# Triangular inverse of a chunked scan from 64-wide diagonal blocks, five iterations and two products for the off-diagonal block

## What was changed

The 128 x 128 matrix is split in diagonal blocks of 64 and one off-diagonal block. T and N are the two halves of the partitions: T is the half in whose rows the off-diagonal block of the result lies, N the other. Both diagonal blocks go through five iterations, as products of 64 x 64 on the diagonal quarters of the array (8 matmuls for 4 heads, where 4 of 128 x 128 were), in half a bank each for E and X. VectorE and ScalarE then read 256 columns an iteration instead of 512. Afterwards two products build the off-diagonal block (HP, then PHP, the latter together with a product by the identity that brings the diagonal block of T into the same bank). GpSimd prepares M in one buffer and two start blocks of 64, clears Rb once a layer, and copies the block of N into Rb; ScalarE copies the half of T.

```diff
@@ -670,29 +676,45 @@
 
             def g_inverse(l, s_, d):
 
+
                 k = (l, s_, d)
-                P, ps = Pm[s_ % 2][d], BB[d]
-                w.wait_ge(*pool_gdn.at(*("P0",) + k))
+                P, H, T, N = Pm[s_ % 2][d], N0[s_ % 2][d], TB[d], NB[d]
+                w.wait_ge(*pool_gdn.at(*("M",) + k))
                 if s_ >= 1:
-                    w.wait_ge(*act_gdn.at("P", 5, l, s_ - 1, d))
+                    w.wait_ge(*act_gdn.at("R", l, s_ - 1, d))
                 for h in range(4):
-                    x = pe.transpose(out=ps[:, h * 128:(h + 1) * 128], in_=P[:, h, :], identity=identf[:])
+                    x = pe.transpose(out=BB[d][:, h * 128:(h + 1) * 128], in_=Mf[d][:, h, :], identity=identf[:])
                 x.then_inc(*pe_gdn.up(("PT",) + k))
                 yield True
-                for it in range(6):
+                for it in range(5):
                     if it == 0:
+                        w.wait_ge(*pool_gdn.at(*("P0",) + k))
                         w.wait_ge(*dve_gdn.at(*("N0",) + k))
+                        w.wait_ge(*act_gdn.at(*("HT",) + k))
                     else:
                         w.wait_ge(*act_gdn.at(*("P", it - 1) + k))
                     for h in range(4):
-                        x = pe.matmul(out=ps[:, h * 128:(h + 1) * 128], lhsT=P[:, h, :], rhs=N0[d][:, h, :], start=True, stop=True)
+                        for b in halves:
+                            x = pe.matmul(out=LO[d][b, h, :], lhsT=P[b, h, :], rhs=H[b, h, :], start=True, stop=True)
                     x.then_inc(*pe_gdn.up(("E", it) + k))
                     yield True
                     w.wait_ge(*dve_gdn.at(*("N", it) + k))
                     for h in range(4):
-                        x = pe.matmul(out=ps[:, h * 128:(h + 1) * 128], lhsT=N1[d][:, h, :], rhs=P[:, h, :], start=True, stop=True)
+                        for b in halves:
+                            x = pe.matmul(out=HI[d][b, h, :], lhsT=N1[d][b, h, :], rhs=P[b, h, :], start=True, stop=True)
                     x.then_inc(*pe_gdn.up(("X", it) + k))
                     yield True
+                w.wait_ge(*act_gdn.at(*("P", 4) + k))
+                for h in range(4):
+                    x = pe.matmul(out=HI[d][T, h, :], lhsT=HG[d][N, h, :], rhs=P[N, h, :], start=True, stop=True)
+                x.then_inc(*pe_gdn.up(("HP",) + k))
+                yield True
+                w.wait_ge(*dve_gdn.at(*("HP",) + k))
+                for h in range(4):
+                    pe.matmul(out=v4(BB[d])[T, h, T], lhsT=P[T, h, :], rhs=identf[T, T], start=True, stop=True)
+                    x = pe.matmul(out=v4(BB[d])[T, h, N], lhsT=P[T, h, :], rhs=HG[d][T, h, :], start=True, stop=True)
+                x.then_inc(*pe_gdn.up(("PHP",) + k))
+                yield True
 
             def g_scan(l, s_, d):
 
@@ -708,7 +730,8 @@
                 x.then_inc(*pe_gdn.up(("KS",) + k))
                 yield True
                 yield True
-                w.wait_ge(*act_gdn.at(*("P", 5) + k))
+                w.wait_ge(*act_gdn.at(*("R",) + k))
+                w.wait_ge(*pool_gdn.at(*("R",) + k))
                 w.wait_ge(*dve_gdn.at(*("x",) + k))
                 for h in range(4):
                     x = pe.matmul(out=CB[d][:, h * 128:(h + 1) * 128], lhsT=Rb[s_ % 2][d][:, h, :], rhs=xv[d][:, h, :], start=True, stop=True)
@@ -1017,17 +1040,21 @@
 
             def g_inverse(l, s_, d):
                 k = (l, s_, d)
-                P, ps = Pm[s_ % 2][d], BB[d]
-                yield True
-                for it in range(6):
+                T, N, R = TB[d], NB[d], Rb[s_ % 2][d]
+                w.wait_ge(*pe_gdn.at(*("PT",) + k))
+                act.copy(out=HG[d][N, :, :], in_=v4(BB[d])[N, :, T]).then_inc(*act_gdn.up(("HT",) + k))
+                yield True
+                for it in range(5):
                     yield True
                     w.wait_ge(*pe_gdn.at(*("X", it) + k))
-                    if it == 5:
-                        if s_ >= 2:
-                            w.wait_ge(*pe_gdn.at("U", l, s_ - 2, d))
-                        P = Rb[s_ % 2][d]
-                    act.copy(out=P, in_=v4(ps)).then_inc(*act_gdn.up(("P", it) + k))
+                    act.copy(out=Pm[s_ % 2][d], in_=HI[d]).then_inc(*act_gdn.up(("P", it) + k))
                     yield True
+                yield True
+                w.wait_ge(*pe_gdn.at(*("PHP",) + k))
+                if s_ >= 2:
+                    w.wait_ge(*pe_gdn.at("U", l, s_ - 2, d))
+                act.copy(out=R[T, :, :], in_=v4(BB[d])[T, :, :]).then_inc(*act_gdn.up(("R",) + k))
+                yield True
 
             def g_scan(l, s_, d):
                 c, k = cd(s_, d), (l, s_, d)
@@ -1383,6 +1410,9 @@
             def m4(ap):
                 return ap.unsqueeze(1).to_broadcast([128, 4, 128])
 
+            def i4(b):
+                return identf[b, b].unsqueeze(1).to_broadcast([64, 4, 64])
+
             def g_decay(l, s_, d):
                 c, k = cd(s_, d), (l, s_, d)
                 D = Dk[d]
@@ -1409,15 +1439,21 @@
 
             def g_inverse(l, s_, d):
                 k = (l, s_, d)
-                ps = BB[d]
+                T, N, ps = TB[d], NB[d], v4(BB[d])
                 w.wait_ge(*pe_gdn.at(*("PT",) + k))
-                tt(N0[d], m4(twoI[:]), v4(ps), ALU.subtract).then_inc(*dve_gdn.up(("N0",) + k))
-                yield True
-                for it in range(6):
+                tt(Pm[s_ % 2][d][T, :, :], i4(T), ps[T, :, T], ALU.add)
+                w.wait_ge(*act_gdn.at(*("HT",) + k))
+                tt(N0[s_ % 2][d][N, :, :], i4(N), ps[N, :, N], ALU.subtract).then_inc(*dve_gdn.up(("N0",) + k))
+                yield True
+                for it in range(5):
                     w.wait_ge(*pe_gdn.at(*("E", it) + k))
-                    tt(N1[d], m4(twoI[:]), v4(ps), ALU.subtract).then_inc(*dve_gdn.up(("N", it) + k))
+                    tt(N1[d], twoI[:].unsqueeze(1).to_broadcast([128, 4, 64]), LO[d], ALU.subtract).then_inc(*dve_gdn.up(("N", it) + k))
                     yield True
                     yield True
+                w.wait_ge(*pe_gdn.at(*("HP",) + k))
+                dve.tensor_copy(out=HG[d][T, :, :], in_=HI[d][T, :, :]).then_inc(*dve_gdn.up(("HP",) + k))
+                yield True
+                yield True
 
             def g_scan(l, s_, d):
                 c, k = cd(s_, d), (l, s_, d)
...
@@ -1616,23 +1656,35 @@
                 pool.tensor_tensor(out=qg[s_ % 3][d], in0=qTb[:, :, cs_], in1=Ebc[d], op=ALU.mult)
                 pool.tensor_tensor(out=kg[s_ % 3][d], in0=kTb[:, :, cs_], in1=Ebc[d], op=ALU.mult).then_inc(*pool_gdn.up(("kg",) + k))
                 yield True
-                P = Pm[s_ % 2][d]
+                T, N = TB[d], NB[d]
                 w.wait_ge(*dve_gdn.at(*("Lk",) + k))
+                if s_ >= 1:
+                    w.wait_ge(*pe_gdn.at("PT", l, s_ - 1, d))
+                pool.tensor_tensor(out=Mf[d], in0=Dk[d], in1=b4(nbet[:, d, c, :]), op=ALU.mult).then_inc(*pool_gdn.up(("Mb",) + k))
+                w.wait_ge(*pool_gdn.now())
+                pool.tensor_tensor(out=Mf[d], in0=Mf[d], in1=m4(masks[:, 2 + d, :]), op=ALU.mult).then_inc(*pool_gdn.up(("M",) + k))
+                w.wait_ge(*pool_gdn.now())
                 if s_ >= 2:
-                    w.wait_ge(*act_gdn.at("P", 5, l, s_ - 2, d))
-                pool.tensor_tensor(out=P, in0=Dk[d], in1=b4(nbet[:, d, c, :]), op=ALU.mult).then_inc(*pool_gdn.up(("Mb",) + k))
+                    w.wait_ge(*pe_gdn.at("PHP", l, s_ - 2, d))
+                pool.tensor_tensor(out=N0[s_ % 2][d][T, :, :], in0=i4(T), in1=Mf[d][T, :, T], op=ALU.subtract).then_inc(*pool_gdn.up())
                 w.wait_ge(*pool_gdn.now())
-                pool.tensor_tensor(out=P, in0=P, in1=m4(masks[:, 2 + d, :]), op=ALU.mult).then_inc(*pool_gdn.up())
+                pool.tensor_tensor(out=Pm[s_ % 2][d][N, :, :], in0=i4(N), in1=Mf[d][N, :, N], op=ALU.add).then_inc(*pool_gdn.up(("P0",) + k))
                 w.wait_ge(*pool_gdn.now())
-                pool.tensor_tensor(out=P, in0=P, in1=m4(identf[:]), op=ALU.add).then_inc(*pool_gdn.up(("P0",) + k))
                 yield True
 
             def g_inverse(l, s_, d):
                 c, k = cd(s_, d), (l, s_, d)
                 if s_ >= 2:
                     w.wait_ge(*pe_gdn.at("DS", l, s_ - 2, d))
+                w.wait_ge(*pool_gdn.now())
                 pool.tensor_tensor(out=kp[s_ % 2][d], in0=ktok[:, c, :].rearrange("p (a b) -> p a b", a=4), in1=b4(ekl[:, d, c, :]),
                                    op=ALU.mult).then_inc(*pool_gdn.up(("kp",) + k))
+                yield True
+                N = NB[d]
+                w.wait_ge(*act_gdn.at(*("P", 4) + k))
+                w.wait_ge(*pool_gdn.now())
+                pool.tensor_copy(out=Rb[s_ % 2][d][N, :, N], in_=Pm[s_ % 2][d][N, :, :]).then_inc(*pool_gdn.up(("R",) + k))
+                w.wait_ge(*pool_gdn.now())
```

(26 more changed lines are left out.)

## The computation

```python
def _gdn_chunk(q, k, v, g, beta, s0):
    ...
    A = jnp.where(strict, jnp.einsum('nbhid,nbhjd->nbhij', kb, kc) * decay, 0.0)
    Tinv = lax.linalg.triangular_solve(A + eye, jnp.broadcast_to(eye, A.shape),
                                       left_side=True, lower=True, unit_diagonal=True)
    u = Tinv @ vb
    w = Tinv @ (kb * jnp.exp(gc)[..., None])

    def step(S, xs):
        qi, ki, ui, wi, gi, di = xs
        v_new = ui - wi @ S
        att = jnp.einsum('bhid,bhjd->bhij', qi, ki) * di
        o = (qi * jnp.exp(gi)[..., None]) @ S + att @ v_new
        gl = gi[..., -1:]
        S = S * jnp.exp(gl)[..., None] + jnp.einsum('bhcd,bhce->bhde', ki * jnp.exp(gl - gi)[..., None], v_new)
        return S, o
```

## The kernel as it stood

| what | value |
|---|---|
| time of the slowest core, median of 3 runs | 1729.16 us (1726.48 to 1729.43) |
| span of the profiled execution, slowest core | 1723.7 us (8 cores: 1715.8 to 1723.7) |
| TensorE busy | 1438.6 us (83%) |
| VectorE busy | 979.2 us (57%) |
| ScalarE busy | 715.2 us (41%) |
| GpSimd busy | 446.4 us (26%) |
| mean granted TensorE clock, by core | 0.949 to 0.954 |
| share of the chain that ended last: lines 693 and 688 of the inverse | 9% and 9% |

### Profiler output for the unedited kernel

How to read it: one execution, slowest core, us unless ns; L and a number is a source line. 1 busy time by engine, 2 the same in 40 slices (tenths; PEclk the granted TensorE clock), 3 DMA queues, 4 the chain that set the end, 5 groups by cost and what they waited for, 6 DMA issues and landing times.

```text
span 1723.7 us, 29185 instructions; the slowest of 8 cores (1715.8 to 1723.7 us)
## 1 busy us (share of the span) xinstructions
PE 1438.6 (83%) x10242; PEld 953.4 (55%) x10324; DVE 979.2 (57%) x1599; ACT 715.2 (41%) x1324; POOL 446.4 (26%) x504
## 2 busy tenths in 40 slices
PE   0776689989599999699977768898859999987998
PEld 0544233565498988544444532255638988873443
DVE  0467486255567677525553858814475677773456
ACT  3467685453233323222234778736413333332220
POOL 0134000242445354200001330013344354440000
PEclk9998899999799999799999989998979999998999
DMA  9900833611000000535506033063100000035542
GB/s 218 124 19 11 110 50 46 94 13 13 13 2 26 10 17 26 88 48 78 83 11 108 22 45 46 4 80 44 13 13 1 25 2 26 26 45 85 79 74 98
DMA packets 92414, 83.50 MB, mean 48 GB/s; under 512 B 8048, under 2 KB 85872, under 8 KB 92272
## 3 DMA queue, kind: packets, MB, share of 16 engines
q0 software_dynamic: 65728, 58.04, 24.7%
q1 hardware_dynamic: 26544, 23.59, 4.5%
HBM read 128.90 MB, written 10.75 MB: 81 GB/s over the span
## 4 chain that ended last, share of the span: by engine, by line
PE 64%; DVE 11%; ACT 9%; issue 9%; DMA 4%; POOL 3%; DVEq 0%; ACTq 0%; POOLq 0%
PE pp L693 9%; PE pp L688 9%; PE pp L773 8%; ACT arena L940 4%; PE pp L436 4%; PE pp L768 4%; PE pp L518 3%; PE pp L565 3%; PE pp L783 3%; DMA wr<-w_mod 3%; DVE arena L1090 2%; PE ps L538 2%; PE pp L608 2%; DVE arena L1098 2%; PE ps L773 2%
## 5 line engine op out<-in xcount | busy, mean ns | idle before, releaser
L940 ACT ACTIVATE arena<-pp 128x1024 bf16<-128x1024 f32 x160 | 157.0, 1022 | 41.8 <-PE ps L538 41.1
L1090 DVE TENSOR_TENSOR wm<-twoI,pp 128x512 f32<-128x512 f32 x112 | 76.8, 685 | 142.7 <-PE pp L688 122.0
L1090 DVE TENSOR_TENSOR arena<-pp,arena 128x512 f32<-128x512 f32 (+2 forms) x125 | 81.8, 655 | 118.1 <-ACT arena L1071 107.2
L773 PE MATMUL pp<-hT,wr 128*128 128x512 bf16 x602 | 146.5, 384 | 0.7
L1029 ACT COPY arena<-pp 128x512 f32<-128x512 f32 x80 | 46.8, 585 | 224.0 <-PE pp L693 224.0
L1253 DVE RECIPROCAL scr<-ps 64x512 f32<-64x512 f32 x32 | 107.4, 3355 | 52.1 <-PE ps L538 51.4
L1564 POOL DMA_DIRECT2D wr<-w_in x32 | 28.2, 885 | 382.2 <-PE pp L768 115.3
L518 PE MATMUL pp<-arena 100*128 100x512 bf16 x320 | 98.9, 392 | 30.1 <-ACT arena L940 26.9
L693 PE MATMUL pp<-arena,wm 128*128 128x128 f32 x768 | 108.8, 285 | 10.9 <-DVE wm L1090 7.9
L688 PE MATMUL pp<-wm,arena 128*128 128x128 f32 x768 | 107.0, 282 | 2.0 <-DVE wm L1090 1.8
L1071 ACT ACTIVATE arena<-pp 128x512 f32<-128x512 f32 x77 | 46.0, 597 | 149.2 <-PE pp L773 143.7
(11 more groups left out here) (310 smaller groups left out, 2934.1 us busy)
## 6 DMA issues: line engine op xcount, KB each, us to landing
wr<-w_in POOLq DMA_DIRECT2D x28, 1024.0 KB, 12.6
wm<-w_mod POOLq DMA_DIRECT2D x16, 512.0 KB, 5.9
wr<-w_br POOLq DMA_DIRECT2D x6, 1024.0 KB, 10.5
wr<-w_mod POOLq DMA_DIRECT2D x4, 1024.0 KB, 37.9
x<-xin SPq DMA_DIRECT2D x8, 512.0 KB, 17.3
wr<-w_o POOLq DMA_DIRECT2D x4, 1024.0 KB, 11.7
y<-x SPq DMA_DIRECT2D x8, 512.0 KB, 2.6
nckv<-arena SPq DMA_DIRECT2D x16, 128.0 KB, 1.7
```

Source lines behind the costliest of these rows:

```text
L773: x = pe.matmul(out=gl[:], lhsT=wgp[:, kc, (oc_ % 4) * 128:(oc_ % 4 + 1) * 128], rhs=hT[:, kc, hf * 512:(hf + 1) * 512], start=(kc == 0), ...
L940: act.activation(out=PT[idx % 2], in_=SP2.tile("S", l, idx)[:], func=AF.Exp, scale=SC).then_inc(*act_attn.up(("PT", l, idx)))
L1090: return dve.tensor_tensor(out=out, in0=in0, in1=in1, op=op)
```

## Measured

New time over old: 0.969, so faster.

The changed kernel takes 1675.3 us, against 1729.4 us before on the same chip: 54 us less, a ratio of 0.969 (95% interval 0.9674 to 0.9705). Medians are over all executions, ratios over those in which no die of the chip ran slow. The likeliest time of the forecast was 1650 us, its range 1585 to 1710 us.

The account below looks back on a forecast made before the run. The prediction took TensorE to bound the scan. Over 16 steps, quarters in turn would save 25 to 40 us and side by side 110 to 140 us, held about equally likely; likeliest 1650 us, range 1585 to 1710 us.

Parts of the forecast that it names:

- TensorE sets the end of the scan: In the scan, TensorE was taken as the limit: busy 38.01 of 40 us at a granted clock of 1.00.
- 24 batches in a step, about 22.5 us: In one old scan step of 30.8 us, TensorE's 24 batches of four f32 products were put at about 22.5 us.
- Either the quarters take turns, or they run side by side with about 0.45 us a batch: Inverse products: batches stay near 0.9 us, saving 25 to 40 us, or take 0.45 us; both about equally likely.
- Side by side, an iteration takes 2.7 us, a step 22 to 24 us, and the gain is 110 to 140 us: In the scan's inverse, the chain of one direction sets the pace, with VectorE and GpSimd close to their limits.
- Losses from the clock when the quarters run side by side: In the scan, the faster case was expected to lose some time to a lower TensorE clock; no size given.
- The way to the other side: In the scan, quarters alternate and clock falls to 0.77: step about 35 us, kernel about 1790 us; slower had chance 0.08.
- two cases: For the quarter products in the scan: taking turns saves 25 to 40 us, side by side 110 to 140 us; equally likely.
- The right case: Quarter products in the scan run side by side: a step of 22 to 24 us, 110 to 140 us saved in all.

## Afterwards

### Why the prediction was right, and which term of it was wrong

The kernel is 54 us faster (ratio 0.969), and the main cause is that the products on the two diagonal quarters of the array run side by side. A batch for one direction went from 0.96 us to about 0.5 us. With the same products in another order, all heads on one quarter and then all on the other, a batch took 0.75 us, the kernel took 1713.5 us, and about 40 of the 54 us were gone. The second cause is the iteration that was dropped. The two together bring more than the sum of each alone. As ratios to the kernel before:

| | products of 128 x 128 | products of 64 x 64 on quarters |
|---|---|---|
| six iterations | 1 | 0.985 |
| five iterations | 0.991 | 0.969 |

Dropping the iteration alone brought 16 us (1709.6 us), the quarters with six iterations 27 us (1701.1 us); on top of five iterations the quarters brought 38 us.

**TensorE sets the end of the scan.** True before: from 480 to 680 us it was busy 187.4 us at a clock of 1.00. But hardly by a margin. When the old form ran five iterations, which takes 3.8 us of products out of a step, the kernel fell by 16 us and not by 61, and the next step's transposes waited 2.9 us a step for GpSimd's preparation. When the decay products were moved forward in that kernel, that wait went and the time stayed at 1710.0 us, as ScalarE's copy had become late. So GpSimd and ScalarE were both within about 1 us a step of being the limit, and their busy shares from 480 to 680 us (49% and 33%, with VectorE at 70%) did not show it.

**24 batches in a step, about 22.5 us.** At the 0.96 us of its own rows this is 23.0 us; nothing else hangs on the half microsecond.

**Either the quarters take turns, or they run side by side with about 0.45 us a batch.** The second is what happened, and 0.45 us was right to within 0.06 us. That many small instructions can be issued fast enough held too: the records start 0.03 us apart. The Trainium skill, page "TensorEngine Tiling (Array Packing)", section "Key Properties", says that different tiles can execute weight loads and matmuls in parallel; the trace agrees, with 16 records on two quarters lasting 0.63 to 0.68 us against 0.65 us for 8 on one quarter.

**Side by side, an iteration takes 2.7 us, a step 22 to 24 us, and the gain is 110 to 140 us.** This step failed. The 2.7 us held for the last iteration only, 2.65 us from 533.48 to 536.13. The shortest step of the kernel after compares with the same step before like this; the rows of the kernel before are

```profile
519.02 0.63 PE L679 MATMUL pp<-identf,arena 128*128 128x128 f32 x4
...
522.62 1.11 PE L688 MATMUL pp<-wm,arena 128*128 128x128 f32 x8
...
541.77 1.13 PE L688 MATMUL pp<-wm,arena 128*128 128x128 f32 x8
...
545.80 1.13 PE L688 MATMUL pp<-wm,arena 128*128 128x128 f32 x8
...
549.82 0.63 PE L679 MATMUL pp<-identf,arena 128*128 128x128 f32 x4
```

| part of one step, us | before | after |
|---|---|---|
| from the transposes to the first product | 3.6 | 3.6 |
| the first four iterations | 19.2 | 15.6 |
| the fifth iteration | 4.0 | 2.6 |
| the sixth, or the off-diagonal block | 4.0 | 3.3 |
| sum | 30.8 | 25.1 |

The four iterations that share the engines with the scan and the decays take 3.9 us each, not 2.7. VectorE's program has the scan's and the decays' operations between the two stores of an iteration, and they end the wait. Before the second product of an iteration TensorE waited this long for VectorE from 480 to 680 us (in all, times, longest), where it was 3.3 us before the change:

```profile
PE pp L704 <- DVE arena L1117: 21.3, 24, 6.0
```

Two of those operations, the additions of the mask, were slower than before (1.35 and 1.65 us on average instead of 0.68 us), because GpSimd's products with the decays now fall on them. Before, these products ran from 522.39 to 526.93 us, and the additions came after them:

```profile
525.77 1.16 POOL L1617 TENSOR_TENSOR wr<-arena,wr 128x512 bf16<-128x512 bf16 x1
...
527.72 0.69 DVE L1090 TENSOR_TENSOR scr<-scr,negm 128x512 f32<-128x512 f32 x1
```

After, VectorE's operation at 525.24 us, which has one input in PSUM, kept its 0.68 us beside the same GpSimd products. The Trainium skill, page "SBUF — State Buffer", section "Who interferes with whom", says that a VectorE instruction with two inputs in SBUF contends with a GpSimd instruction that reads SBUF; by that rule the trace agrees, with these two additions. What the contention alone costs was not shown. With GpSimd's kp products earlier the first addition fell to 0.95 us, the second stayed at 1.61 us, and the kernel took 1670.9 us, a change within the measurement. With the decay products two turns earlier in the changed kernel the additions took 0.89 and 0.84 us, but ScalarE's copies of P came late in turn, and the kernel took 1684.9 us, about 10 us more than the changed kernel.

One cost was put at nothing: changing between products of 128 x 128 and of 64 x 64. A batch of 64 x 64 starts 0.15 us behind a record of 128 x 128, where a batch of the same size as that record started 0.05 us behind it. A step changes 12 times. An estimate from these numbers is 1.2 us a step, 19 us in all, if every change costs the 0.1 us and none hides behind a wait; no run tried it.

**Losses from the clock when the quarters run side by side.** Foreseen, but given no size. The shortest step saves 5.7 us, which over 16 steps would be 91 us; the seven steps of the first layer save 3.1 us on average, and the scans became 56 us shorter. The two late steps took 31.5 and 34.0 us, about as before (33.1 and 32.2 us). The clock was 0.84 in the first of them. In the second VectorE waits for a small operation behind GpSimd's large ones, TensorE stands for 6 us, and the clock then is 0.53 for five microseconds. With those small operations moved to the front of GpSimd's queue the kernel took 1662.1 us, about 10 us less; 7.6 us of it are TensorE's shorter waits. A mean clock of 0.93, with 1.2 and 2.4 GHz as the two levels, from 480 to 680 us means about 28 of the 200 us at 1.2 GHz. As an estimate, this costs at most 14 of the 200 us, if TensorE worked all that time. How much it does cost was read and not tried: there was no run that kept TensorE's clock up by itself.

**The way to the other side.** It needed quarters that take turns and a low clock; the first condition was not met. With the order of products changed so that they mostly did, and the clock at 0.89 from 480 to 680 us, the kernel was still 12 us faster than before.

The likeliest time of 1650 us was a mean of two cases that lie far apart. The right case was the better one, but its gain was half of its estimate, so the measured time lies between the two and inside the range. That it came within 25 us of the likeliest time is in good part luck.

### What to carry to other kernels

When the busiest engine gives up work in a loop where all engines take turns, price the new step by the chain through the other engines' queues, with the operations of other stages in it, and not by the bare loop. A test that costs little is to drop one iteration of the old form: here it gave 16 of 61 us and told at once how near the next limit was. Price a step by several of its kind, not by the shortest: here they ran from 25.1 to 34.0 us. Products on independent quarters of the array should alternate between the quarters; the order alone was worth about 40 us here.

### What the runs showed of the hardware that was not expected

- Products on different quarters of the array also overlap across program order. In the kernel with grouped products, a record of the second direction started at 513.04 us, while the first direction's last record, which stands earlier in TensorE's program, started at 513.21 us.
- The two quarters write different partitions of the same PSUM bank and still ran side by side: 16 records in about 0.5 us.
- Going from a product of 128 x 128 to one of 64 x 64 took 0.15 us from start to start (528.69 to 528.84 us), where going on with 128 x 128 took 0.05 us in the kernel before (539.79 to 539.84 us).
- A wait of TensorE of 6 us was followed by a granted clock of 0.53 in the next five microseconds, in which 16 records took 1.12 us instead of 0.68 us. Before the change, from 480 to 680 us, the clock was 1.00 throughout.
